# Time mixing by 64x64 blocks on 64x64 tiles of the PE array

**Profile.** How to read it: one execution, slowest core, us unless ns; L and a number is a source line. 1 busy time by engine, 2 the same in 40 slices (tenths; PEclk the granted TensorE clock), 3 DMA queues, 4 the chain that set the end, 5 groups by cost and what they waited for, 6 DMA issues and landing times. The chain is left out here.

```text
span 2568.0 us, 36092 instructions; the slowest of 8 cores (2535.1 to 2568.0 us)
## 1 busy us (share of the span) xinstructions
PE 2186.9 (85%) x15005; PEld 1888.4 (74%) x15005; DVE 959.9 (37%) x1633; ACT 569.4 (22%) x1177; POOL 957.5 (37%) x525
## 2 busy tenths in 40 slices
PE   5999999999946889999999999909995999974554
PEld 5999999999935888999899989904442777753321
DVE  3200000000017567777777777513552000022314
ACT  2100000000003334444444444301221000012210
POOL 2111111122145355556555653235663447500102
PEclk9999999999967989999999999957887999987776
DMA  6421121112142921121112110054442223237431
GB/s 188 118 69 66 66 68 60 62 61 80 60 106 46 182 53 36 32 53 37 36 32 54 36 36 5 9 153 179 156 146 102 78 104 138 73 99 143 139 121 72
DMA packets 111064, 215.41 MB, mean 84 GB/s; under 512 B 12636, under 2 KB 62612, under 8 KB 110728
## 3 DMA queue, kind: packets, MB, share of 16 engines
q1 hardware_dynamic: 100768, 171.56, 24.4%
q0 software_dynamic: 10112, 41.53, 4.8%
q10 hardware_dynamic: 24, 0.02, 0.0%
HBM read 162.24 MB, written 69.26 MB: 90 GB/s over the span
## 5 line engine op out<-in xcount | busy, mean ns | idle before, releaser
L179 PE MATMUL ei_ps<-ei_w_high,x_high 128*128 128x336 f32 (+4 forms) x1616 | 493.8, 306 | 29.9 <-DVEq L223 21.3
L179 PE MATMUL ei_ps<-ei_w_high,x_low 128*128 128x336 f32 (+4 forms) x1616 | 494.1, 306 | 0.0
L179 PE MATMUL ei_ps<-ei_w_low,x_high 128*128 128x336 f32 (+4 forms) x1616 | 493.6, 305 | 0.0
L179 PEld LDWEIGHTS ei_ps<-ei_w_high,x_high 128*128 128x128 f32 (+2 forms) x1616 | 296.7, 184 | 32.7 <-DVEq L223 21.3
L179 PEld LDWEIGHTS ei_ps<-ei_w_low,x_high 128*128 128x128 f32 (+2 forms) x1616 | 297.0, 184 | 1.8
L179 PEld LDWEIGHTS ei_ps<-ei_w_high,x_low 128*128 128x128 f32 (+2 forms) x1616 | 296.1, 183 | 1.8
L208 DVE COPY ei_stage<-ei_ps 128x336 f32<-128x336 f32 (+4 forms) x101 | 48.4, 480 | 585.4 <-PE ei_ps L179 585.4
L156 POOL TENSOR_TENSOR ei_w_high<-ei_w,ei_one 128x2688 fp32r<-128x2688 f32 (+1 forms) x13 | 54.1, 4165 | 508.5 <-PE ei_ps L179 499.3
L1164 PE MATMUL eo_b<-eo_w,eo_yT 128*128 128x512 f32 (+1 forms) x352 | 184.5, 691 | 8.5 <-ACT eo_yT L1279 8.5
L179 PE MATMUL oi_ps<-oi_w_high,x_high 128*128 128x512 f32 (+2 forms) x416 | 164.7, 396 | 20.2 <-DVEq L223 20.2
L208 ACT COPY ei_stage<-ei_ps 128x336 f32<-128x336 f32 (+4 forms) x101 | 42.2, 418 | 595.6 <-PE ei_ps L179 595.6
(11 more groups left out here) (275 smaller groups left out, 4036.4 us busy)
## 6 DMA issues: line engine op xcount, KB each, us to landing
oi_w<-in_odd_w_in POOLq DMA_DIRECT2D x10, 2048.0 KB, 8.9
s_p<-ei_stage SPq DMA_DIRECT2D x120, 168.0 KB
eo_taps<-s_p SPq DMA_DIRECT2D x30, 512.0 KB, 9.0
em_cur<-s_p SPq DMA_DIRECT2D x32, 384.0 KB, 5.3
em_prv<-s_p SPq DMA_DIRECT2D x32, 384.0 KB, 7.1
ei_w<-in_w_rec POOLq DMA_DIRECT2D x8, 1344.0 KB, 8.4
s_p<-oi_stage SPq DMA_DIRECT2D x42, 256.0 KB, 2.0
out_kv_sample<-in_cache SPq DMA_DIRECT2D x1, 8160.0 KB
```

The costliest lines, as they stand in the source:

```text
L179: mm = nc.tensor.matmul(ps[n % NB][0:rows, 0:cw], x[:, k, lo:lo + rows], y[:, b, k, 0:cw], start=(k == 0 and i == 0), stop=(k == KD - 1 an ...
```

**Timings so far.**

| | us |
|---|---|
| median of 3 runs | 2576.03 |
| lowest and highest | 2570.87, 2584.51 |
| span of the profiled execution, slowest core | 2568.0 |
| spans of the 8 cores in it | 2535.1 to 2568.0 |
| project_in "ei" | 0 to 729 |
| time_mix | 729 to 1692 |
| project_out "eo", project_in "oi" | 1692 to 2280 |
| attention, merge, project_out "oo" | 2280 to 2568 |
| PE, DVE, ACT, POOL busy, share of the span | 85%, 37%, 22%, 37% |

**Reference program.**

```python
def step(S, inp):
    r_t, w_t, k_t, v_t, kk_t, a_t = inp
    sa = jnp.einsum('bhij,bhj->bhi', S, -kk_t)
    S = (S * w_t[:, :, None, :] + sa[..., None] * (kk_t * a_t)[:, :, None, :]
         + v_t[..., None] * k_t[:, :, None, :])
    return S, jnp.einsum('bhij,bhj->bhi', S, r_t)
```

**Patch.** The block-diagonal tiles go. z, b, k and r are written once, natural, 128 partitions wide (zn, bn, kn, rn); one transpose of 128x128 turns two units at once, so each name takes four instead of eight, into one bank. All products of units become two 64x64 ones, side 0 on the array's rows 0 to 63 and side 1 on rows 64 to 127; each_head alternates the sides. AM, X and Ym are 64 wide instead of 128. T and X live together in TX (in X's slot while it is built): blocks_of_two makes the transpose by a product with an identity c_eye, and each level_tx makes T by X times Ym and X by Ym times X, into two halves of a bank, which one ACT copy (new_tx) takes out. Right-hand sides and outputs share banks 6 and 7 (one for each parity of the pair), with the first products (values) ahead of the rest; the state's increment uses banks 3 and 4, preparation bank 2, U bank 5. The states are loaded and stored by four DMAs each instead of one. All five lists are written anew.

Cut to its core:

```diff
-        bdz, bdr = sb("bdz", [P, UNITS, 2, HD]), sb("bdr", [P, UNITS, 2, HD])
-        bdb, bdk = sb("bdb", [P, BD_RING, UNITS, 2, HD]), sb("bdk", [P, BD_RING, UNITS, 2, HD])
+        zn, rn = sb("zn", [P, AW]), sb("rn", [P, AW])
+        bn, kn = sb("bn", [P, BD_RING, AW]), sb("kn", [P, BD_RING, AW])
...
-                for e, r_ in enumerate(e_rows):
-                    m = g.tensor_tensor(bdk[r_, b, :, e, :], by_unit(kp[:])[r_], by_unit(pinv[:])[r_], ALU.mult)
-                m.then_inc(s["kbd"], 1)
...
+                g.tensor_tensor(kn[:, t % BD_RING, :], kp[:], pinv[:], ALU.mult).then_inc(s["k_nat"], 1)
+                g.tensor_tensor(by_chunk(rn[:]), r_of(t), by_chunk(pc[:]), ALU.mult).then_inc(s["r_nat"], 1)
...
+            def new_tx(t, lv):
                 for g in range(2):
...
+                    act.wait_ge(s["tx_mm"], tx_count(t, lv, g))
+                    if lv == 0:
+                        m = a.copy(flat(TX[:, g, 0, :, :]), bank[g][:, 0:GW])
+                    elif lv < L:
+                        m = a.copy(TX[:, g].rearrange("p x u n -> p (x u n)"), bank[g])
+                    else:
+                        m = a.copy(flat(X[:, t % SLOTS, group[g], :]), bank[g][:, GW:])
...
+            def products(t, g):
+                for l in range(2):
+                    p = 2 * g + l
+                    for j, keys_T in enumerate((bT, kT)):
+                        for h in range(2):
+                            for e in range(2):
+                                moving = zr[e_rows[h], t % SLOTS, p, e, :, :].rearrange("p j i -> p (j i)")
+                                o = 4 * CHUNK * l + 2 * CHUNK * j
+                                m = mm(bank[2 + 2 * g + h][e_rows[e], o:o + 2 * CHUNK],
+                                       keys_T[e_rows[h], P * p + CHUNK * e:P * p + CHUNK * (e + 1)], moving, start=True, stop=True)
...
             def level_y(t, lv):
                 for g in range(2):
-                    pe.wait_ge(s["t_new"], level_count(t, lv, g))
-                    for u in range(HP * g, HP * g + HP):
-                        m = mm(bank[g][:, P * (u % HP):P * (u % HP + 1)], AM[:, t % SLOTS, u, ZB, :], T[:, u, :], start=True, stop=True)
+                    pe.wait_ge(s["tx_new"], tx_count(t, lv - 1, g))
+                    for q, e, r_, col in each_head():
+                        m = mm(bank[g][r_, col], AM[r_, t % SLOTS, HP * g + q, ZB, :], TX[r_, g, 0, q, :], start=True, stop=True)
                     m.then_inc(s["y_mm"], 1)
...
+            def level_tx(t, lv):
                 for g in range(2):
                     pe.wait_ge(s["ym"], level_count(t, lv, g))
                     if lv < L:
+                        for q, e, r_, col in each_head():
+                            mm(bank[g][r_, col], TX[r_, g, 1, q, :], Ym[r_, HP * g + q, :], start=True, stop=True)
+                    for q, e, r_, _ in each_head():
+                        m = mm(bank[g][r_, GW + HD * q:GW + HD * (q + 1)], Ym[r_, HP * g + q, :], TX[r_, g, 1, q, :], start=True, stop=True)
+                    m.then_inc(s["tx_mm"], 1)
```

More of the change, by code:

```diff
@@ L279, in rwkv_constants @@
     same = (i[:, None] // CHUNK) == (i[None, :] // CHUNK)
[L280 to L288, removed]
-    return np.ascontiguousarray(np.concatenate([c.astype(np.float32) for c in cols], axis=1))
-CONST_W = (6 + LEVELS - 1) * P + 2
+    tri = same & (i[:, None] <= i[None, :])
+    r, n = (i % CHUNK)[:, None], np.arange(CHUNK)[None, :]
+    upto, before, eye = r <= n, r < n, r == n
+    off = [eye | (r // (2 * m) == n // (2 * m)) & (r // m > n // m) for m in (2, 4, 8, 16, 32)]
+    first = eye | (r // 2 == n // 2) & before
+    half, row = i[:, None] // CHUNK, i[:, None] % CHUNK
+    ends = np.concatenate([(half == e) & (row < n_) for n_ in (CHUNK, DT) for e in range(2)], axis=1)
+    cols = [tri, before, upto, before, upto, first, *off, eye, ends]
+    return np.ascontiguousarray(np.concatenate([c.astype(np.float32) for c in cols], axis=1))
+C_KINDS = P
+C_FIRST = C_KINDS + 4 * CHUNK
+C_OFF = C_FIRST + CHUNK
+C_EYE = C_OFF + (LEVELS - 1) * CHUNK
+C_ENDS = C_EYE + CHUNK
+CONST_W = C_ENDS + 4
 class Seq:
@@ L446, in load @@
                     sp.wait_ge(s["kp"], t - SLOTS + 1)
-                    sp.wait_ge(s["rbd"], t - SLOTS + 1)
+                    sp.wait_ge(s["r_nat"], t - SLOTS + 1)
                     sp.wait_ge(s["shifted"], t - SLOTS + 1)
@@ L812, in rec_rhs @@
                     act.wait_ge(s["rhs_mm"], index[t, c] + 1)
-                    a.copy(rhs[:], bank[6][:, 0:GW]).then_inc(s["rhs"], 1)
+                    a.copy(by_side(rhs[:]), of_chunk(0)).then_inc(s["rhs"], 1)
             def rec_u(t, c):
@@ L817, in rec_u @@
                     act.wait_ge(s["u_mm"], index[t, c] + 1)
-                    a.copy(U[:], bank[6][:, GW:]).then_inc(s["u"], 1)
+                    a.copy(U[:], bank[U_BANK][:, 0:GW]).then_inc(s["u"], 1)
             def rec_y(t, c):
@@ L918, in products @@
                 for done in ("z_out", "r_out", "b_out", "k_out"):
-                    pe.wait_ge(s[done], 2 * t + g + 1)
-                for u in range(HP * g, HP * g + HP):
-                    o = 4 * CHUNK * (u % 2)
-                    to = bank[product_banks[g][u // 2 % 2]]
-                    moving = zr[:, u, :, :].rearrange("p j i -> p (j i)")
-                    mm(to[:, o:o + P], bT[:, u, :], moving, start=True, stop=True)
-                    m = mm(to[:, o + P:o + 2 * P], kT[:, u, :], moving, start=True, stop=True)
-                    if u % 2:
-                        m.then_inc(s["a_mm"], 1)
+                    pe.wait_ge(s[done], t + 1)
@@ L989, in rec @@
                     if c == 0:
-                        pe.wait_ge(s["x_new"], level_count(t, L, 1))
-                    for q in range(HP):
-                        m = mm(bank[6][:, GW + HD * q:GW + HD * (q + 1)], X[:, b, HP * c + q, :], rhs[:, col(q)], start=True, stop=True)
+                        pe.wait_ge(s["tx_new"], tx_count(t, L, 1))
+                        if has(t + 1):
+                            pe.wait_ge(s["masked"], 4 * (t + 2))
+                    for q, e, r_, col in each_head():
+                        m = mm(bank[U_BANK][r_, col], X[r_, b, HP * c + q, :], rhs[r_, col], start=True, stop=True)
                     m.then_inc(s["u_mm"], 1)
```

341 lines of the change are left out of this document (157 added, 184 removed).

**Effect.** The kernel now needs 7.2% less time.

The changed kernel takes 2387.1 us (median of 4 runs) where the kernel before takes 2573.5: a ratio of 0.928, 95% interval 0.9254 to 0.9306. Forecast were 2388 and a range of 2350 to 2475. The profiled execution spans 2383.3 us, where I had 2378. Some executions of any of these kernels run at a lower granted clock and take longer (one of the changed kernel's four took 2499.4 us); the ratios, and the medians in the table of the experiments, leave them out.

A forecast was written before the change was run, and what follows sets the result against it. PE bound the kernel at 51.3 us a step; afterwards POOL's loop with its loads would, at 39.9. With start and end that saves 190 us: span 2568.0 to 2378, median 2386, given as 2388; range 2350 to 2475.

The forecast's parts named there:

- PE's cost a record: Each of the 736 records a step on 64x64 tiles takes 0.032 us, ends 0.018 and 0.057.
- rival (a): Row tiles don't overlap when writing one PSUM bank: 51.8 us a step, no change, 2583 us; chance 5%.
- The term for products: 64 records a step with 128 moving columns at 0.054 us each, two tiles at a time: 3.5 us.
- PE's sum: PE's work in a steady step at full clock: 32.9 us instead of 50.3.
- Rival (c): PE's clock falls for part of a step, mean 0.85: path 42.4 us, total 2425 us; chance 10%.
- They cost nothing: DVE and ACT work doesn't grow; DVE's 38.1 us a step and ACT's 22.6 lie under 39 us.
- POOL's loop of 39.0: Keys, wait for the load, shift, finish, norm_k, DVE's part and signals take 39.0 us a step, longer than PE's path.
- A microsecond for two loops that disturb each other: Allowance on the steady step for two loops of nearly one length, making it 39.9 us.
- PE's path of 36.6: PE's work of a step plus waits estimated from the order: 36.6 us.
- the sign I named against myself: PE's gaps over 7 us with POOL waiting elsewhere too: the levels' chain through ACT and DVE sets the pace.
- Place of PE's wait: PE's longest wait of a step comes before level_tx of level 3; slack some 2.5 us.
- Start and end: Around the steady steps: held load about 896, kp(3) at 914, last loop 36.6 us, 68 us after kp(16).

The follow-up runs named there:

- e8: Changed kernel with all products of the first row half of the array issued before those of the second, instead of alternating: 2468.6 us, ratio 0.9568.
- e7: Changed kernel with three products that nobody reads put before PE's wait for the masks: 2371.3 us, ratio 0.9203.
- e1: Changed kernel with the two longest POOL instructions of shift (1536 elements) each cut into three of 512: 2378.1 us, ratio 0.9243.
- e2: Changed kernel with POOL's finish cut from three instructions to one, bonus product and bias add left out: 2379.5 us, ratio 0.9259.
- e5: Changed kernel with shift's two 1536-element POOL instructions in three pieces each and finish without bonus product and bias: 2337.3 us, ratio 0.9052.
- e12: Changed kernel with shift's long POOL instructions in pieces of 512, a third load slot and three unread products before PE's mask wait: 2327.5 us, ratio 0.9034.
- e3: Changed kernel with level_y's products of levels 1 and 2 made twice, 64 records more a step: 2380.2 us, ratio 0.9265.

**Why the prediction was right, and where it was not.**

- **PE's cost a record**: right. 0.032 taken, 0.032 measured; the two row tiles do write one bank side by side, and one tile alone costs 0.058 (e8), where the row with 8 moving columns gave 0.057. The Trainium skill's sentence that different row tiles can't access a PSUM bank simultaneously (TensorEngine Tiling (Array Packing), Restrictions and Gotchas) would have made this rival (a), 2583 us; the measurement decides against it as a price. The term for products was too high: 8 records in 1144.70 - 1144.48 = 0.22 us are 0.027 each, where I took 0.054. The products use four tiles and not two at a time, and 0.107/4 is 0.027.
- **PE's sum**: 32.9 forecast, 32.9 busy. But the sum assumed a clock of 1.00 and the busy time is at 0.91; at full clock the work is less, as 64 records of products are 1.7 us and not 3.5. Two errors of a microsecond or two cancel here, which is luck. Rival (c) was partly true, and by e7 cost nothing that could be measured.
- **"They cost nothing", of DVE and ACT**: this step failed. DVE's busy total did fall to 32.2 us a step, but a total says nothing of when an operation is held. Operations of 0.42 us took 3.60 under shift, on the way to blocks_of_two. The sign stood in the trace before:

```profile
1158.87 3.89 POOL L518 TENSOR_TENSOR em_prv<-em_prv,em_cur 128x1536 f32<-128x1536 f32 x1
```

```profile
1161.17 1.87 DVE L614 TENSOR_SCALAR em_wa<-em_wa 128x512 f32<-128x512 f32 x1
```

 The same operation takes 0.42 us in the changed kernel, where it comes before shift (L612, at 1021.73). In the kernel before such holds lay under PE's work: its wait for DVE's X was 0.40 us.
- **POOL's loop of 39.0**: right as a loop, and only half the story. Its parts came out (forecast in brackets) as keys 6.0 (5.7), load 10.9 (10.35), shift 12.2 (12.6), finish 4.0 (4.85) and norm_k to keys 6.8 (5.45), the excess a wait of kp for the state: 39.9. e1 shows it as the bound of most steps once the holds are short; e2 shows that shortening it alone gives nothing.
- **"A microsecond for two loops that disturb each other"**: the 39.9 was hit, 39.9 measured, but this microsecond was a guess and had no row behind it. The second loop I thought of as PE's path of 36.6; it was 40, of PE, the holds and the low clock. That is why the sign I named against myself appeared: PE's gaps add up to 7.1 us and POOL waits for kp too. By that sign POOL alone doesn't set the pace, and e2 and e5 confirm it.
- **Place of PE's wait**: wrong. Said before level_tx 3, found before blocks_of_two, where 4.1 us a step were measured and 1.9 forecast.
- **Start and end**: the held load came at 897.49, where I had 896; but kp(3) came at 926.3 and not 914, since in that step kp waited for the state and so for PE (12.63 us of POOL's wait), not for norm_k. The last loop took 32.5 us, not 36.6, and from kp(16) to the sample's store it took 1496.4 - 1439.2 = 57 us and not 68. The start 12 late and the end 15 short cancel. The span came out 5 us over its 2378, and the median lies 4 above the span where I had added 8 and then 2. That the total lies within 1 us of 2388 is partly luck. The rows (POOL, then SP, changed kernel):

```profile
926.28 1.27 POOL L541 TENSOR_TENSOR em_rkp<-em_prv,em_kp 128x512 f32<-128x512 f32 x1 [12.63 <-DVE em_kp L631]
...
1406.67 1.27 POOL L541 TENSOR_TENSOR em_rkp<-em_prv,em_kp 128x512 f32<-128x512 f32 x1 [4.39 <-DVE em_kp L631]
...
1439.19 1.27 POOL L541 TENSOR_TENSOR em_rkp<-em_prv,em_kp 128x512 f32<-128x512 f32 x1 [11.36 <-DVE em_kp L631]
```

```profile
1496.39 0.63 SPq L462 DMA_DIRECT2D s_yas<-em_yout  x2
1497.07 2.50 SPq L502 DMA_DIRECT2D out_rwkv<-em_S  x4
1499.61 2.79 SPq L502 DMA_DIRECT2D out_rwkv_sample<-em_S  x4
```

 The eight DMAs of the states take 5.3 us of issue, 0.66 each, where two took 0.8.

**What to carry to other kernels.**

When a change takes a third off the work of the bounding engine, look in the old trace for operations of one form whose durations differ: each long one can mark another engine's hold, and the hold may lie on the path once the cover is gone. Before you shorten a loop, measure the next one: two loops of one length answer to no single edit, and only edits to both show it. Keep GpSimd's instructions short beside VectorE work that somebody waits for, and count a hold as what is left of GpSimd's instruction, not as the length of VectorE's. Here that went for instructions of 512 elements and more, and not for those of 8. When a step is a mean, list the single steps first: e12's 37.5 is 35.5 with a few long ones.

**What the runs showed of the hardware that was not expected.**

- A DVE operation of 8 elements took 2.71 us and one of 256 took 3.60 under a GpSimd instruction of 1536 elements (0.17 at 911.75 us and 0.42 at 1023.86, with no such instruction beside them); a reduction and operations with a PSUM input did not lengthen. Nor did an operation with two SBUF inputs inside a GpSimd instruction of 8 elements that lasts 1.64 us (0.68, thirteen times).
- 64x64 products take 0.032 us a record on two row tiles in turn within one bank, 0.042 when the tile changes every eight records, and 0.058 where only one tile works: the second tile buys nearly half. On all four tiles, with 128 moving columns, a record takes 0.027.
- Behind a wait of 3.88 us 16 records took 0.90 us instead of 0.51, at granted clocks of 0.50 and 1.00 (1.2 and 2.4 GHz). More work in the gap (e7) or just behind it (e3) raised the mean clock from 0.91 to 0.96 and 0.94, at no cost in time.
- 64 records placed where they delay DVE cost 4.4 us a step, and the same 64 elsewhere nothing.
- In the fastest kernel PE stood still for 1.9 to 2.6 us in four of eleven steps, also in the middle of a group of products, and the profile shows nothing that it waited for.
